# The second feed-forward begins with two plain chunks instead of four, in other banks; sums of h are formed between the updates of x, and the reciprocal comes later

### What does this kernel compute?

```
x = x + 0.5 * swiglu_ffn(rms_norm(x, ffn1_norm), ffn1_w_in, ffn1_w_out)
h = rms_norm(x, mix_norm)
...                                      # attention and recurrent branch
x = x + concat([y_attn, y_rnn]) @ w_out_proj
x = x + 0.5 * swiglu_ffn(rms_norm(x, ffn2_norm), ffn2_w_in, ffn2_w_out)

def rms_norm(x, g):  return x * rsqrt(mean(x * x) + 1e-6) * g
def swiglu_ffn(h, w_in, w_out):          # w_in 1024 x 5632, w_out 2816 x 1024
    g, u = split(h @ w_in, 2)
    return (silu(g) * u) @ w_out
```

### What was edited?

The number of plain chunks of the second feed-forward goes from four to two. Its two plain chunks use banks 3, 4, 6 and 7, the sum of squares bank 5. VectorE forms T1 to T4 of the first two pairs of tiles between the updates of x, and what was spread over four plain chunks (the remaining sums, their splits, the sums of weights of the first Winograd chunk) stands ahead of or in the steps of the two that are left. The reciprocal of the root moves from before the first plain chunk's step into it. In the code, `act` is ScalarE's program, `dve` VectorE's, `pe` TensorE's.

```diff
--- before.py
+++ after.py
@@ -62,7 +62,7 @@
 FIRST_TILE = (0, GROUP[0])
 
 
-PLAIN = (4, 4)
+PLAIN = (4, 2)
 
 SLOT = KT * 2 * P
 IN_COLS = KT * 2 * P
@@ -242,7 +242,7 @@
         ya_lo = region("ya_lo", [P, HEADS * SEQ], F32R, places["kT"])
 
         bank = [stack.enter_context(nc.psum_tensor(f"bank{i}", [P, SEQ], F32)) for i in range(8)]
-        SUM_BANKS, COL_BANK = (6, 4, 6), 5
+        SUM_BANKS, COL_BANK = (6, 4, 5), 5
         OUT_BANK = 6
         GATE_BANKS = (4, 5)
         AT_BANK, O_BANK = 4, 5
@@ -372,10 +372,10 @@
             return bank[3 * (c % 2) + n][:, 0:HALF]
 
 
-        PLAIN_BANKS = ((0, 1), (3, 4), (2, 7), (5, 6))
+        PLAIN_BANKS = (((0, 1), (3, 4), (2, 7), (5, 6)), ((3, 4), (6, 7)))
 
         def plain_bank(f, c, g):
-            return bank[PLAIN_BANKS[c - C_FFN[f]][g]][:, :]
+            return bank[PLAIN_BANKS[f][c - C_FFN[f]][g]][:, :]
 
         def half(t, c, n):
             return t[:, c % 2 * SEQ + n * HALF:c % 2 * SEQ + (n + 1) * HALF]
@@ -601,7 +601,22 @@
                 act.activation(t_hi[:, at:at + HALF], t_block(p, T1), ACT.Copy, scale=gain(f, 2 * p))
                 act.activation(t_hi[:, at + HALF:at + 4 * HALF], pairbuf[p % 2][:, T2 * HALF:(T4 + 1) * HALF], ACT.Copy).then_inc(t_high, 1)
 
+            def plain_step2(c):
+                first_wino = C_IN2 + PLAIN[1]
+                if c == C_IN2:
+                    a_highs(first_wino)
+                    s_highs(first_wino, 0, c)
+                    s_highs(first_wino, 2)
+                    s_highs(first_wino, 3)
+                    s_highs(first_wino, 5, c + 1)
+                    silu(1, c)
+                    act_highs(1, c)
+                else:
+                    silu(1, c)
+
             def plain_step(f, c):
+                if f == 1:
+                    return plain_step2(c)
                 k = c - C_FFN[f]
                 first_wino = C_FFN[f] + PLAIN[f]
                 if k == 0:
@@ -692,10 +707,11 @@
                     squares(EARLY_SQUARES, KT - 2)
                 else:
                     sum_highs(3)
-                t_bases(f, 0)
+                    root(3)
+                t_bases(f, 2 * f)
                 if f == 0:
                     squares(KT - 2, KT - 1)
-                t_bases(f, 1)
+                t_bases(f, 2 * f + 1)
                 if f == 0:
                     squares(KT - 1, KT)
                     act.wait_ge(consts_made, CONSTS_FIRST)
@@ -704,8 +720,9 @@
                     sum_highs(1)
                     root(1)
                 else:
-                    root(3)
-                    highs(c0 + 2, IN_COLS)
+                    minus_highs(c0 + PLAIN[1])
+                    t_highs(f, 2)
+                    t_highs(f, 3)
                 for c in range(c0, c0 + FFN_CHUNKS):
                     {"P": plain_step, "W": wino_step, "O": out_step}[kind(c)](f, c)
 
@@ -878,6 +895,10 @@
                 if k >= 2:
                     act.wait_ge(sq_added, 2 * KT + k - 1)
                 square(k, k % 2)
+                if k in (1, 3):
+                    t_bases(1, k // 2)
+                if k in (4, 6):
+                    t_highs(1, k // 2 - 2)
             ffn(1)
 
 
@@ -927,20 +948,22 @@
 
             LATER, EARLIER = slice(HALF, SEQ), slice(0, HALF)
 
-            def t_made_of(f, p):
+            def t_made_of(f, p, parts=range(2)):
 
                 even, odd = tile(x, 2 * p), tile(x, 2 * p + 1)
                 g_even, g_odd = gain(f, 2 * p), gain(f, 2 * p + 1)
                 steps = 2 * (KT // 2 * f + p)
-                if p >= 2:
-                    dve.wait_ge(t_low, KT // 2 * f + p - 1)
-                dve.tensor_tensor(t_block(p, T1), even[:, LATER], even[:, EARLIER], ALU.subtract).then_inc(t_step, 1)
-                dve.wait_ge(t_base, KT // 2 * f + p + 1)
-                dve.scalar_tensor_tensor(t_block(p, T3), even[:, EARLIER], g_even, t_block(p, B22), ALU.mult, ALU.subtract)
-                dve.wait_ge(t_step, steps + 1)
-                dve.scalar_tensor_tensor(t_block(p, T2), t_block(p, T1), g_even, t_block(p, B22), ALU.mult, ALU.add).then_inc(t_step, 1)
-                dve.wait_ge(t_step, steps + 2)
-                dve.scalar_tensor_tensor(t_block(p, T4), odd[:, LATER], g_odd, t_block(p, T2), ALU.mult, ALU.subtract).then_inc(t_sums, 1)
+                if 0 in parts:
+                    if p >= 2:
+                        dve.wait_ge(t_low, KT // 2 * f + p - 1)
+                    dve.tensor_tensor(t_block(p, T1), even[:, LATER], even[:, EARLIER], ALU.subtract).then_inc(t_step, 1)
+                    dve.wait_ge(t_base, KT // 2 * f + p + 1)
+                    dve.scalar_tensor_tensor(t_block(p, T3), even[:, EARLIER], g_even, t_block(p, B22), ALU.mult, ALU.subtract)
+                if 1 in parts:
+                    dve.wait_ge(t_step, steps + 1)
+                    dve.scalar_tensor_tensor(t_block(p, T2), t_block(p, T1), g_even, t_block(p, B22), ALU.mult, ALU.add).then_inc(t_step, 1)
+                    dve.wait_ge(t_step, steps + 2)
+                    dve.scalar_tensor_tensor(t_block(p, T4), odd[:, LATER], g_odd, t_block(p, T2), ALU.mult, ALU.subtract).then_inc(t_sums, 1)
 
             def t_lows(f, p):
                 at = p * 4 * SEQ + T1 * HALF
@@ -1045,7 +1068,26 @@
                     dve.wait_ge(prod_made, FT * f + k - 1)
                 dve.tensor_tensor(both(gate_s, c), plain_bank(f, c, 0), rstd[:, :], ALU.mult).then_inc(g_scaled, 1)
 
+            def plain_step2(c):
+                first_wino = C_IN2 + PLAIN[1]
+                if c == C_IN2:
+                    s_lows(first_wino, 0)
+                    s_lows(first_wino, 2)
+                    reciprocal_root(3)
+                    s_lows(first_wino, 3)
+                    s4(first_wino)
+                    gate(1, c)
+                    s_lows(first_wino, 5)
+                    product(1, c)
+                    act_lows(1, c)
+                else:
+                    gate(1, c)
+                    s123(first_wino + 1)
+                    product(1, c)
+
             def plain_step(f, c):
+                if f == 1:
+                    return plain_step2(c)
                 k = c - C_FFN[f]
                 first_wino = C_FFN[f] + PLAIN[f]
                 if k == 0:
@@ -1220,10 +1262,12 @@
                     reciprocal_root(1)
                 else:
                     sum_lows(3)
-                    t_made_of(f, 0)
-                    reciprocal_root(3)
-                    lows(c0 + 2, IN_COLS)
-                    t_made_of(f, 1)
+                    t_lows(f, 1)
+                    t_made_of(f, 2)
+                    t_made_of(f, 3)
+                    s123(c0 + 2)
+                    t_lows(f, 2)
+                    t_lows(f, 3)
                 for c in range(c0, c0 + FFN_CHUNKS):
                     {"P": plain_step, "W": wino_step, "O": out_step}[kind(c)](f, c)
 
@@ -1465,6 +1509,10 @@
                     dve.wait_ge(chunk_used, USED(C_PROJ + 2 + k // 4))
                 dve.wait_ge(p_added, k + 1)
                 dve.tensor_tensor(tile(x, k), bank[k][:, :], tile(x, k), ALU.add).then_inc(x_updated, 1)
+                if 2 <= k < 6:
+                    t_made_of(1, k // 2 - 1, (k % 2,))
+                if k == 6:
+                    t_lows(1, 0)
                 gained(h_tile(t_lo, k), h_tile(t_hi, k), k, 2 * KT + k, COL_G2)
                 add_square(2 * KT + k, k % 2)
             ffn(1)
@@ -1512,6 +1560,9 @@
                     if f == 1 and k % (KT // 2) == 0:
                         pe.wait_ge(low_made, lows_through(c) - 1 + k // (KT // 2))
                     pe.wait_ge(h_low, 2 * KT * f + k + 1)
+                    if f == 1 and k == 0:
+
+                        pe.wait_ge(x_updated, X_UPDATED[1] + 5)
                     for g in range(2):
                         in_tile(f, c, g, (k,))
                 if f == 1:
@@ -1522,8 +1573,8 @@
                 in_tile(f, c, 0, range(KT // 2))
                 pe.wait_ge(low_made, lows_through(c))
                 in_tile(f, c, 0, range(KT // 2, KT))
-                if c - C_FFN[f] == PLAIN[f] - 1:
-                    pe.wait_ge(root_made, (1, 3)[f])
+                if c == C_IN1 + PLAIN[0] - 1:
+                    pe.wait_ge(root_made, 1)
                 if meanwhile:
                     in_tile(f, c, 1, range(KT // 2))
                     meanwhile()
@@ -1544,11 +1595,14 @@
                         pe.wait_ge(s_low, count(i, 8, 4 * w + S_OPS.index(op) + 1))
                     if op == 0:
                         if k < PLAIN[f] + 2:
-                            pe.wait_ge(prod_made, FT * f + k - 3)
+                            pe.wait_ge(prod_made, FT * f + k - PLAIN[f] + 1 - f)
                         else:
                             pe.wait_ge(post, count(i, 10, 5 * w - 5))
                     if op == 2 and k < PLAIN[f] + 2:
-                        pe.wait_ge(g_scaled, FT * f + k - 1)
+                        if f == 0:
```

(3 more changed lines are left out.)

### What does the profiler show before the change?

The page is one execution under the profiler, slowest core; times in us unless marked ns, Lnnn a source line. Parts: engine busy times, 40 slices in busy tenths (PEclk is TensorE's granted clock), DMA queues, the critical chain, the costliest instruction groups (busy, mean ns, idle before and its releaser), DMA issues.

```text
span 895.1 us, 14557 instructions
## 1 busy us (share of the span) xinstructions
PE 885.6 (99%) x5458; PEld 787.9 (88%) x5458; DVE 670.4 (75%) x1203; ACT 476.7 (53%) x811; POOL 66.2 (7%) x97
## 2 busy tenths in 40 slices
PE   8999999999999999999999999999999999999998
PEld 7899988999999888888886778899988899999886
DVE  6998864788887567876889877798853788887342
ACT  6766522477755244456657655476621567765120
POOL 0011100112110000000000000011100111210000
PEclk9999999999999999999999999999999999999999
DMA  7366533676775323322221021267633667775340
GB/s 243 130 145 176 143 118 105 165 202 177 184 176 149 107 90 145 105 85 94 94 95 48 1 95 51 98 159 180 163 100 123 165 171 195 179 184 152 106 129 35
DMA packets 26685, 117.70 MB, mean 131 GB/s; under 512 B 3216, under 2 KB 3344, under 8 KB 19344
## 3 DMA queue, kind: packets, MB, share of 16 engines
q1 hardware_dynamic: 16128, 88.32, 28.5%
q0 software_dynamic: 10512, 28.84, 17.6%
HBM read 86.74 MB, written 2.10 MB: 99 GB/s over the span
## 4 chain that ended last, share of the span: by engine, by line
PE 96%; DVE 2%; ACT 1%; DMA 1%; issue 0%; SPq 0%; ACTq 0%; DVEq 0%
PE bank L1478 31%; PE bank L1480 31%; PE bank L1479 31%; PE bank L1705 1%; PE bank L1728 1%; DMA raw<-w_in_dram 1%; PE bank L1718 0%; PE bank L1639 0%; DVE o L1446 0%; DVE w_lo L900 0%; ACT w_hi L532 0%; ACT sq L831 0%; SPq L414 0%; DVE ws_lo L977 0%; PE bank L1493 0%
## 5 line engine op out<-in xcount | busy, mean ns | idle before, releaser
L1478 PE MATMUL bank<-t_hi,w_hi 128*128 128x256 f32 (+1 forms) x848 | 252.7, 298 | 0.5 <-DVE w_lo L1238 0.3
L1480 PE MATMUL bank<-t_hi,w_lo 128*128 128x256 f32 (+1 forms) x848 | 251.0, 296 | 0.0
L1479 PE MATMUL bank<-t_lo,w_hi 128*128 128x256 f32 (+1 forms) x848 | 250.8, 296 | 0.0
L1478 PEld LDWEIGHTS bank<-t_hi,w_hi 128*128 128x128 f32 x848 | 159.2, 188 | 6.8 <-DVE w_lo L1238 0.7
L1480 PEld LDWEIGHTS bank<-t_hi,w_lo 128*128 128x128 f32 x848 | 159.2, 188 | 5.6
L1479 PEld LDWEIGHTS bank<-t_lo,w_hi 128*128 128x128 f32 x848 | 158.9, 187 | 5.4
L532 ACT ACTIVATE w_hi<-raw 128x1024 fp32r<-128x1024 f32 (+2 forms) x106 | 89.0, 888 | 129.6 <-PE bank L1480 129.6
L1478 PE MATMUL bank<-act_hi,w_hi 128*128 128x512 f32 x352 | 137.0, 389 | 0.0
L1480 PE MATMUL bank<-act_hi,w_lo 128*128 128x512 f32 x352 | 137.0, 389 | 0.0
L1479 PE MATMUL bank<-act_lo,w_hi 128*128 128x512 f32 x352 | 136.9, 389 | 0.0
L900 DVE TENSOR_TENSOR w_lo<-raw,w_hi 128x1024 fp32r<-128x1024 f32 (+2 forms) x106 | 103.5, 1018 | 9.5 <-ACT w_hi L532 9.0
(11 more groups left out here) (230 smaller groups left out, 1600.0 us busy)
## 6 DMA issues: line engine op xcount, KB each, us to landing
raw<-w_in_dram SPq DMA_DIRECT2D x43, 1024.0 KB, 4.8
w_lo<-raw POOLq DMA_DIRECT2D x36, 512.0 KB, 5.5
w_lo<-raw POOLq DMA_DIRECT2D x36, 256.0 KB, 3.3
raw<-w_out1b_dram SPq DMA_DIRECT2D x8, 768.0 KB, 4.3
raw<-w_qkv_dram SPq DMA_DIRECT2D x6, 1024.0 KB, 4.7
raw<-w_out2b_dram SPq DMA_DIRECT2D x8, 768.0 KB, 4.4
raw<-w_out1a_dram SPq DMA_DIRECT2D x8, 640.0 KB, 3.9
raw<-w_out2a_dram SPq DMA_DIRECT2D x8, 640.0 KB, 3.8
```

Source lines behind the costliest of these rows:

```text
L1478: pe.matmul(dst, s_hi, m_hi, start=first, stop=False, skip_group_check=added)
L1479: pe.matmul(dst, s_hi, m_lo, start=False, stop=False, skip_group_check=added)
L1480: return pe.matmul(dst, s_lo, m_hi, start=False, stop=last, skip_group_check=added)
```

### How fast was the old version?

| | |
|---|---|
| time, median of 3 runs | 896.56 us |
| profiled execution: its own time / span | 896.91 / 895.1 us |
| TensorE matmul busy | 885.6 us (99%) |
| VectorE busy | 670.4 us (75%) |
| ScalarE busy | 476.7 us (53%) |
| granted TensorE clock, all 40 slices | 9 (90% of full speed or more) |
| chain that ended last | TensorE 96%, VectorE 2%, ScalarE 1%, DMA 1% |

### What was expected?

The prediction took TensorE to bound the kernel, its matmuls gapless through the four plain chunks. It summed -1.9 (saving) + 0.4 (small wait) + 5.3 (long wait) + 0.2 (later products) = +4.0 us: 900.5 us, between 898.0 and 902.5.

### What happened to the run time?

New time over old: 1.0064, so slower.

The kernel with the change takes 902.05 us (median of 6 runs, 901.65 to 902.43) against 896.62 us before (896.35 to 896.74): a ratio of 1.0064, with an interval of 1.0054 to 1.0073. It is 5.4 us slower. The profiled execution took 902.05 us, its span 900.3 us.

A forecast was written before the change was run, and what follows sets the result against it.

The forecast's parts named there:

- The long wait: At the first Winograd chunk's fourth product: TensorE stands still about 5.3 us for ScalarE's first copy, due near 581 us.
- The saving: Second feed-forward: two chunks changed from plain (10.99 us) to Winograd (10.06 us) save 1.9 us, all on TensorE.
- The small wait: VectorE's split of the sum of squares comes about 1 us later, which costs TensorE about 0.4 us.
- The table load: On ScalarE after the gate, ahead of the first plain SiLU: 1.28 us, within some 7 us of steps before the copy.

### Why was the prediction right, and what it missed?

The main cause: with two plain chunks, ScalarE and VectorE have not finished their work when TensorE reaches the first Winograd chunk, and TensorE stands still for 5.3 us at its fourth product, then works for 4.6 us at half the granted clock. Taking 2.9 us of VectorE (the reciprocal, left out) and 1.28 us of ScalarE (the table load, moved into idle time) out of the chain of steps ahead of the second SiLU, all else in its order, brought the kernel from 902.05 to 897.54 us, against about 896.5 before.

The forecast was 4.0 us of loss (900.5 us, between 898.0 and 902.5), the measured loss is 5.4. The mechanism was right; one term of the loss, the half clock, stood nowhere in the sum, and the result lies inside the range by 0.45 us only because the range was wide.

**The long wait** was forecast as 5.3 us, between ScalarE's first copy and the fourth product, with the copy near 581 us. It is 5.29 us, and the copy ran at 580.06. The step of the forecast that carried it was to read the two engines' programs in order, and to add up the durations of the kernel before: VectorE's sums and splits, a reciprocal of 3.35 us, the table load, the SiLU, the product, its two parts, the second gate and the second SiLU, each waiting for the one ahead. VectorE's sums and splits were put at about 11 us and took 10.5 (558.99 to 569.50 us); from the end of the reciprocal to the copy was put at some 7 us and took 7.2 (572.84 to 580.06).

**Why the wait is there** can now be told more sharply than the forecast did. It is not the copy's place: with the copies taken before the SiLUs, the same wait, 5.2 us, stood at the sixth product, and the kernel took 902.16 us. It is not the reciprocal's: with the reciprocal put back ahead of the sums TensorE waited 1.5 us at the first product and 3.6 at the fourth, and the kernel took 902.35 us. Nor did the one thorough reordering tried help: with the Winograd chunk's own steps ahead of the plain chunks' products on both engines, four waits of 5.5 us in sum were left, and 901.36 us. Only a shorter chain ahead of the second SiLU shortened it: 2.6 us of wait and 899.33 us without the reciprocal, 1.4 us and 897.54 us with the SiLU table brought early as well. The second step took no work away: the load still ran, at 569.13 us, where ScalarE had nothing to do. So the place of a step matters where moving it takes it out of the chain in which each engine waits for the other; the three orders above left that chain as long as it was: the second SiLU came 31.6 to 31.8 us after the start of the first plain chunk in each of them, 31.7 us in the changed kernel, and 28.8 and 27.5 us in the two runs with a shorter chain. Whether an order of the full work could shorten it enough is not settled, nor was the early table tried with the reciprocal kept.

**What the two plain chunks had been good for.** In the kernel before, the second SiLU came at 580.71 us, 9.7 us after its chunk had ended on TensorE, more than after the change (8.7 us). But plain chunks cost TensorE 10.99 us each and their SiLUs came only 6.6 us apart; two more of them let the engines catch up to 1.4 us by the fourth SiLU. Winograd chunks give no such time: their SiLUs follow one another at 10.06 us.

**The saving** was put at 1.9 us, with 10.06 us for a Winograd chunk. That distance is the loop of ScalarE and VectorE (SiLU, copies, splits, sums, gate, the next SiLU), and not TensorE's time. In the trace before, the twelve chunks of the second Winograd group keep TensorE from 706.86 to 825.74 us with hardly a gap, so 9.91 us each. The term should have been 2 x (10.99 - 9.91) = 2.2 us. When TensorE was kept busy with filler matmuls through the wait, the SiLUs still stood 10.06 us apart, which shows that the loop does not hang on TensorE's lateness.

**The half clock** was missing from the sum. TensorE issued its last matmul before the wait at 574.99 us; the granted clock was 1.00 up to 578, 0.57 in the next two microseconds, then 0.50 (1.2 GHz), and back at 1.00 from 586. Seven groups of three matmuls ran at 0.62 to 0.77 us each instead of 0.353: from 580.57 to 585.16, 4.59 us instead of 2.47, so 2.1 us. With TensorE kept busy the clock stayed at 1.00, and the time fell by 0.75 us only, to 901.30, since the loop of 10.06 us is the next limit right behind: in that run's later chunks the product that waits for ScalarE's second copy starts 10.06 us after that of the chunk before (632.41 and 642.47 us). The Trainium skill, "TensorE: Matmul & The Clock Gate", section "Why this matters for your kernels", warns that an idle gap between bursts of matmuls takes the clock back to half speed; the trace agrees, with 0.50 behind the wait of 5.3 us, and that sentence would have pointed to the missing term.

**The small wait** for the sum of squares was put at 0.4 us. From the start of the first plain chunk to the start of the second it took 559.67 - 547.84 = 11.83 us against 11.46 before, so 0.37 us. The reason given was that more work between the updates of x brings VectorE's split of the sum about 1 us later. It holds, with 0.8 us: counted from the start of the first plain chunk the split ended 11.15 us on (558.99 - 547.84), against 10.36 before (558.90 - 548.54). By the profile's own time it stood at the same place, but only because this stage began 0.70 us earlier. In the profile without the reciprocal and with the table early, where the stage began at 548.54 us as before, the split ended at 559.76 us:

```profile
559.07 0.69 DVE L939 TENSOR_TENSOR sq_sum_lo<-sq_sum,sq_sum_hi 128x512 fp32r<-128x512 f32 x1
```

**The table load** of 1.28 us in front of the first SiLU was in the forecast, and the trace has it there, at 574.85. "ScalarE: Activation LUTs" of the Trainium skill, section "What ACT_TABLE_LOAD costs", gives about 1,283 ns for the load, and about 1,380 ns more for a drain. The trace agrees on the load; no drain is to be seen, as the SiLU begins 0.02 us behind it.

The sum as it was, from the first plain chunk to the end of the first Winograd group: two plain chunks less, -22.0; two Winograd chunks more, +19.8; the small wait and a second plain chunk that took 11.20 instead of 10.99 us, +0.6; the long wait, +5.5 from matmul to matmul; the half clock, +2.1; together +6.0, where the traces have 109.64 against 103.77, +5.9. The stage began 0.70 us earlier in the profile after, and that leaves the 5.2 us between the spans. TensorE's own program ahead of the stage is the same in both; over the eight profiles the stage begins between 547.71 and 548.54 us, and no run was made to explain that.

### What carries over to other kernels?

TensorE at 99% busy does not say that its helpers have time to spare: look up how far behind TensorE each helper is (here 9.7 us at the second chunk, before the change), and what lets it catch up, before a dense stage is exchanged for one that asks more of the helpers. Read the pace of a loop from each engine alone: 10.06 us between SiLUs and 9.91 us of matmuls were two limits side by side, and a gain in one is cut off by the other. A step of a helper is worth moving if that takes it out of the chain in which the helpers wait for one another: the table load in idle time gave 1.3 us, three other orders gave nothing clear. A wait of some microseconds on TensorE is to be priced with the clock behind it.

### What did the runs show of the hardware that was not expected?

The clock can fall after TensorE has gone back to work. With the Winograd chunk's steps put first on both engines, a wait of 2.0 us ended at 581.06 us and one of 2.9 us at 590.39; the granted clock was 1.00 up to 591, then 0.53 and 0.50 in the next two microseconds, with TensorE busy in both. The wait of 1.4 us with the table brought early was not followed by a fall.

At a granted clock of 1.00, the matmuls of 256 columns were issued 0.1133 us apart in some stretches and 0.1178 in others: three in 0.340 us ahead of the filler, three in 0.353 at the same place of the changed kernel, in the same instructions. No run here shows what decides it.
